# Recurrent gates in three rounded matmul passes, with part of the weight splitting moved from GpSimd to VectorE

### Which function is being tuned?

```python
def block_diag_linear(x, w, bias):
    b, l, _ = x.shape
    y = jnp.einsum('blnc,ncd->blnd', x.reshape(b, l, LRU_BLOCKS, LRU_BS), w)
    return y.reshape(b, l, D_RNN) + bias

def rg_lru_dir(xc, wa, ba, wx, bx, lam, h0):
    r = jax.nn.sigmoid(block_diag_linear(xc, wa, ba))
    ig = jax.nn.sigmoid(block_diag_linear(xc, wx, bx))
    log_a = -LRU_C * r * jax.nn.softplus(-lam)
    a = jnp.exp(log_a)
    mult = jnp.sqrt(-jnp.expm1(2.0 * log_a))
    return linear_scan(a, mult * (ig * xc), h0)

# in the layer
gate_in, x_in = jnp.split(h @ lru_w_in[o].astype(f32), 2, axis=-1)
xc = centred_dwconv(x_in, lru_conv_w[o].astype(f32), lru_conv_b[o].astype(f32))
h_f, s_f = rg_lru_dir(xc, ...)
h_b, s_b = rg_lru_dir(jnp.flip(xc, 1), ...)
mix = (jax.nn.gelu(gate_in) * (h_f + jnp.flip(h_b, 1))) @ lru_w_out[o].astype(f32)
```

### Which lines change?

In all blocks but the last, the gates' matmuls become three rounded passes. ScalarE makes the rounded copy `xc_hi`, and VectorE the low part `xc_lo`. GpSimd splits the gates' weights (`gate_hi`, `gate_lo`). For 14 of the projections' weight units (two ahead of the loop, twelve in it) GpSimd keeps the rounding and VectorE makes the low part (`weights_low`). The last block keeps its float32 gates. Cut to its core:

```diff
             def load_gates(b):
-                sp.wait_ge(mini_done, at(b, BLK_MINIS, AT_MIX[1].minis))
+                sp.wait_ge(gate_split, at(b, 1, 1))
...
-            with pool.Fori(outs + 1, AT_MLP[1].units // 2) as i:
+            blocks = AT_MIX[1].units // 2
+            with pool.Fori(outs + 1, blocks + 1) as i:
+                split(i, 0)
+                split(i, 1)
...
+            split_gates(0)
+            with pool.Fori(0, KT - 2) as b:
+                for s in range(2):
+                    pool.wait_ge(raw_landed[s], at(b, 16, 16 * (blocks + 2)))
+                    pool.wait_ge(unit_done, at(b, BLK_UNITS, 2 * (blocks + 1) + s - 1))
+                    pool.sem_inc(passed, 1)
+                    pool.tensor_copy(w_hi[:, s, :], w_raw[:, s, :]).then_inc(hi_done, 1)
+                pool.wait_ge(gate_landed, at(b, 64, 128))
+                pool.wait_ge(mini_done, at(b, BLK_MINIS, AT_MIX[1].minis + BLK_MINIS))
+                pool.sem_inc(passed, 1)
+                pool.tensor_copy(gate_hi[:], gate_w[:]).then_inc(gate_part_hi, 1)
+                pool.wait_ge(gate_part_hi, at(b, 1, 2))
+                pool.tensor_tensor(gate_lo[:], gate_w[:], gate_hi[:].bitcast(F32), ALU.subtract).then_inc(gate_split, 1)
+            high(blocks + KT - 1, 0)
+            high(blocks + KT - 1, 1)
...
                     if j == 0:
-                        pe.wait_ge(gate_landed, at(b, 64, 64))
-                        pe.wait_ge(xc_ready, b + 2)
-                    for c in range(BANKS):
-                        last_mm = pe.matmul(psum[:, s, c, 0:CH], gate_w[:, 2 * d + kind, :], xc[:, c * CH:(c + 1) * CH], start=True, stop=True)
+                        pe.wait_ge(gate_landed if last else gate_split, 64 * KT if last else at(b, 1, 2))
+                        pe.wait_ge(xc_ready if last else xc_split, b + 2 if last else at(b, 1, 1))
+                    passes = ((gate_w, xc),) if last else ((gate_hi, xc_hi), (gate_hi, xc_lo), (gate_lo, xc_hi))
+                    for n, (w, v) in enumerate(passes):
+                        for c in range(BANKS):
+                            last_mm = pe.matmul(psum[:, s, c, 0:CH], w[:, 2 * d + kind, :], v[:, c * CH:(c + 1) * CH],
+                                                start=(n == 0), stop=(n == len(passes) - 1))
...
+            def xc_high(b):
+                act.wait_ge(xc_ready, b + 2)
+                act.activation(xc_hi[:], xc[:], ACT.Copy).then_inc(xc_part_hi, 1)
...
+                if xc_next:
+                    xc_high(b + 1)
                 for d in range(2):
                     act.wait_ge(under_root, at(b, 2, d + 1))
...
             conv_bias(None, 0)
-            with act.Fori(0, KT - 1) as b:
-                lru_block(b, False)
+            xc_high(0)
+            with act.Fori(0, KT - 2) as b:
+                lru_block(b, False, True)
+            lru_block(KT - 2, False)
...
+            def xc_low(b):
+                dve.wait_ge(xc_part_hi, at(b, 1, 1))
+                dve.tensor_tensor(xc_lo[:], xc[:], xc_hi[:].bitcast(F32), ALU.subtract).then_inc(xc_split, 1)
...
+            def weights_low(b, unit):
+                s = unit % 2
+                dve.wait_ge(hi_done, at(b, BLK_UNITS, U0 + unit + 1))
+                dve.wait_ge(split_done, at(b, BLK_UNITS, U0 + unit + 2))
+                dve.tensor_tensor(w_lo[:, s, :], w_raw[:, s, :], w_hi[:, s, :].bitcast(F32), ALU.subtract).then_inc(split_done, 1)
...
                                              op0=ALU.subtract, op1=ALU.mult).then_inc(under_root, 1)
+                if more == 2:
+                    xc_low(b + 1)
                 if more:
                     output_gate(b, False)
+                    if more == 2:
+                        weights_low(b, 4)
...
                 if more == 2:
                     input_out(b + 2, b, BLK_NEXT_X, 3)
+                    weights_low(b, 5)
...
             input_out(0, None, 0, 0)
+            weights_low(None, 2)
             steps.enter(None, 6)
             convolution(0)
             steps.leave(1)
+            xc_low(0)
             input_out(1, None, 1, 1)
+            weights_low(None, 3)
```

More of the change, by code:

```diff
@@ L270, in build @@
         gate_w = sb("gate_w", [4, P], tables_at + 4 * 1160)
+        gate_at = tables_at + 4 * 2 * LAT
+        gate_hi = sb("gate_hi", [4, P], gate_at, F32R)
+        gate_lo = sb("gate_lo", [4, P], gate_at + 4 * 4 * P, F32R)
+        xc_hi = tile_at(9, "xc_hi", F32R)
+        xc_lo = sb("xc_lo", [TOK], mod_raw_at, F32R)
         raw_regions = raw_at
@@ L399, in build @@
         xc_ready = sem("xc_ready")
+        xc_part_hi = sem("xc_part_hi")
+        xc_split = sem("xc_split")
+        gate_part_hi = sem("gate_part_hi")
+        gate_split = sem("gate_split")
         gate_landed = sem("gate_landed")
@@ L686, in _ @@
             pool.nop().then_inc(split_done, 2)
+            pool.nop().then_inc(gate_split, 1)
             pool.memset(ones[:], 1.0).then_inc(ones_set, 1)
@@ L717, in _, with high, split_gates @@
             split(outs, 1)
-            with pool.Fori(outs + 1, AT_MLP[1].units // 2) as i:
+            blocks = AT_MIX[1].units // 2
+            def high(i, s):
+                pool.wait_ge(raw_landed[s], at(i, 16, 16))
+                pool.wait_ge(unit_done, i * 2 + (s - 1))
+                pool.sem_inc(passed, 1)
[3 more added lines that the diff above has]
+                split(i, 1)
+            def split_gates(b):
+                pool.wait_ge(gate_landed, at(b, 64, 64))
+                pool.wait_ge(mini_done, at(b, BLK_MINIS, AT_MIX[1].minis))
+                pool.sem_inc(passed, 1)
+                pool.tensor_copy(gate_hi[:], gate_w[:]).then_inc(gate_part_hi, 1)
+                pool.wait_ge(gate_part_hi, at(b, 1, 1))
+                pool.tensor_tensor(gate_lo[:], gate_w[:], gate_hi[:].bitcast(F32), ALU.subtract).then_inc(gate_split, 1)
[4 more added lines that the diff above has]
+                    pool.wait_ge(unit_done, at(b, BLK_UNITS, 2 * (blocks + 1) + s - 1))
+                    pool.sem_inc(passed, 1)
+                    pool.tensor_copy(w_hi[:, s, :], w_raw[:, s, :]).then_inc(hi_done, 1)
+                pool.wait_ge(gate_landed, at(b, 64, 128))
+                pool.wait_ge(mini_done, at(b, BLK_MINIS, AT_MIX[1].minis + BLK_MINIS))
+                pool.sem_inc(passed, 1)
+                pool.tensor_copy(gate_hi[:], gate_w[:]).then_inc(gate_part_hi, 1)
+                pool.wait_ge(gate_part_hi, at(b, 1, 2))
+                pool.tensor_tensor(gate_lo[:], gate_w[:], gate_hi[:].bitcast(F32), ALU.subtract).then_inc(gate_split, 1)
+            high(blocks + KT - 1, 0)
+            high(blocks + KT - 1, 1)
+            for s in range(2):
+                pool.wait_ge(split_done, AT_OUT[1].units + s + 2)
+                split(blocks + KT, s)
+            with pool.Fori(blocks + KT + 1, AT_MLP[1].units // 2) as i:
                 split(i, 0)
@@ L1594, in mix_high, with lru_block @@
                 act.activation(h_hi[:, k, 0:TOK], mix[:, k, :], ACT.Copy).then_inc(part_hi, 1)
-            def lru_block(b, last_block):
+            def lru_block(b, last_block, xc_next=False):
                 gate_items = LAST_GATES if last_block else BLK_GATES
```

### What did one profiled run look like?

The page is one execution under the profiler, slowest core; times in us unless marked ns, Lnnn a source line. Parts: engine busy times, 40 slices in busy tenths (PEclk is TensorE's granted clock), DMA queues, the critical chain, the costliest instruction groups (busy, mean ns, idle before and its releaser), DMA issues.

```text
span 2584.0 us, 42040 instructions
## 1 busy us (share of the span) xinstructions
PE 2525.7 (98%) x15122; PEld 2469.2 (96%) x15122; DVE 1793.5 (69%) x3174; ACT 796.5 (31%) x1266; POOL 786.6 (30%) x575
## 2 busy tenths in 40 slices
PE   8999999999999999999999999999999999999998
PEld 6999999899999999999999888889999999999997
DVE  6888878658576585675769899956756556656674
ACT  5333323222011011021124666723422422432323
POOL 1221212322222222222223112122445445545531
PEclk8999999999999999999999999999999999999999
DMA  6422222312222222222222211132111011111131
GB/s 249 160 72 69 87 78 68 131 50 66 66 74 73 65 82 64 76 70 65 80 66 80 96 41 41 29 142 80 40 49 49 32 49 49 34 47 49 41 123 74
DMA packets 261656, 190.71 MB, mean 74 GB/s; under 512 B 9286, under 2 KB 253766, under 8 KB 260295
## 3 DMA queue, kind: packets, MB, share of 16 engines
q1 hardware_dynamic: 260004, 174.71, 22.1%
q10 hardware_dynamic: 1570, 14.93, 1.4%
HBM read 170.20 MB, written 19.41 MB: 73 GB/s over the span
## 4 chain that ended last, share of the span: by engine, by line
PE 84%; DVE 11%; issue 2%; ACT 1%; DMA 1%; SPq 0%; POOL 0%; DVEq 0%; ACTq 0%; POOLq 0%
PE psum L810 67%; PE psum L1141 12%; DVE mod_sum L1759 2%; PE psum L1191 2%; PE psum L837 1%; DVE h_lo L1792 1%; DVE h_lo L1785 1%; DVE sumsq L1730 1%; DMA mod_raw<-in_mod_w 1%; DVE x L1816 1%; DVE sumsq L1801 1%; DVE mod_sum L1754 0%; DVE s_bwd L2172 0%; DVE v_raw L2215 0%; PE psum L1006 0%
## 5 line engine op out<-in xcount | busy, mean ns | idle before, releaser
L810 PE MATMUL psum<-h_hi,w_hi 128*128 128x384 f32 (+1 forms) x2880 | 672.1, 342 | 12.3 <-POOL w_lo L700 5.2
L810 PE MATMUL psum<-h_lo,w_hi 128*128 128x384 f32 (+1 forms) x2880 | 659.0, 337 | 0.0
L810 PE MATMUL psum<-h_hi,w_lo 128*128 128x384 f32 (+1 forms) x2880 | 658.9, 337 | 0.0
L810 PEld LDWEIGHTS psum<-h_hi,w_hi 128*128 128x128 f32 x2880 | 513.3, 189 | 26.2 <-issue 13.0
L698 POOL CAST w_hi<-w_raw 128x1024 fp32r<-128x1024 f32 x120 | 127.3, 1061 | 1306.8 <-PE psum L810 794.5
L810 PEld LDWEIGHTS psum<-h_lo,w_hi 128*128 128x128 f32 x2880 | 518.0, 189 | 0.0
L810 PEld LDWEIGHTS psum<-h_hi,w_lo 128*128 128x128 f32 x2880 | 517.5, 189 | 0.0
L1759 DVE SCALAR_TENSOR_TENSOR mod_sum<-mod_raw,cond,mod_sum 128x128 f32<-128x128 f32 x1120 | 333.7, 367 | 11.1 <-DMA mod_raw<-in_mod_w 2.3
L1816 DVE SCALAR_TENSOR_TENSOR x<-psum,mod,x 128x768 f32<-128x768 f32 (+2 forms) x264 | 145.8, 610 | 236.7 <-PE psum L810 236.7
L700 POOL TENSOR_TENSOR w_lo<-w_raw,w_hi 128x1024 fp32r<-128x1024 f32 x120 | 288.4, 2403 | 9.6
L1975 DVE TENSOR_TENSOR x<-x,psum 128x576 f32<-128x576 f32 x280 | 203.6, 752 | 104.4 <-PE psum L1141 104.1
(11 more groups left out here) (300 smaller groups left out, 3083.7 us busy)
## 6 DMA issues: line engine op xcount, KB each, us to landing
w_raw<-in_mlp_w SPq DMA_DIRECT2D x128, 512.0 KB, 4.1
mod_raw<-in_mod_w SPq DMA_DIRECT2D x160, 256.0 KB, 2.9
w_raw<-in_ab_w_in SPq DMA_DIRECT2D x24, 512.0 KB, 4.5
x_spill<-x ACTq DMA_DIRECT2D x2, 4608.0 KB, 14.5
w_raw<-in_lru_w_in SPq DMA_DIRECT2D x16, 512.0 KB, 4.5
x<-x_spill SPq DMA_DIRECT2D x2, 2880.0 KB, 9.5
x_old<-x_spill SPq DMA_DIRECT2D x8, 576.0 KB, 6.8
x_rows<-in_x_sample SPq DMA_DIRECT2D x8, 512.0 KB, 6.9
```

The lines of the kernel that those rows point to most:

```text
L810: mm = pe.matmul(psum[:, s, c, 0:end - c * CH], w, v[:, k, c * CH:end], start=(first and n == 0 and w is hi[k] and v is in_hi), stop=(last ...
```

### How fast was the old version?

| | before |
|---|---|
| median of 3 runs | 2583.0 us (2579.02 to 2586.45) |
| profiled execution | 2586.13 us, span 2584.0 us |
| mean granted TensorE clock | 0.992 |
| TensorE (PE) busy | 2525.7 us, 98% |
| VectorE (DVE) busy | 1793.5 us, 69% |
| ScalarE (ACT) busy | 796.5 us, 31% |
| GpSimd (POOL) busy | 786.6 us, 30% |

### What happened to the run time?

The edit hardly moved the run time (+0.33%).

The changed kernel took 2593.03 us (median of 8 runs, 2587.87 to 2599.41) against 2584.9 us for the kernel before: the ratio is 1.0033, with a 95% interval of 1.0022 to 1.0045. It is slower by about 8 us, which is clear of the noise.

A forecast was written before the change was run, and what follows sets the result against it. The prediction took TensorE and VectorE as both nearly full in the recurrent blocks, their waits keeping block length within half a microsecond. Adding 3 us at the start and about zero in seven blocks gave 2586 us, range 2578 to 2594.

The forecast's parts named there:

- TensorE's saving: Recurrent blocks: projections in three passes suggest gates 1.7 us shorter per block; only about 0.5 us collectable, TensorE's cycle about 33.0 us.
- The first gates: Start of the recurrent blocks: rounding and low part stand between convolution and gates(0), about 2.8 us on the path once.
- The move of the low parts: Recurrent blocks: moving GpSimd's low-part passes away returns about 4.1 us to VectorE, which takes on two weight low parts, 1.2 us each.
- VectorE's cycle: Recurrent blocks: 32.7 to 33.9 us, GpSimd's gate subtraction holding VectorE up to 1.2 us; block length kept within half a microsecond.
- only for the start: At the first gates: less granted clock may follow TensorE's idle time; no separate size given.
- The sum: Whole kernel: +3 us at the start, about zero in seven blocks, giving 2586 us.
- The other side: Seven blocks: GpSimd's gate pass does not hold VectorE, TensorE keeps 1.7 us each, about 2574 us; faster given 0.15.

### Why was the prediction right in its range, and which term was too small?

The forecast was 2586 us (2578 to 2594), 3 us over the 2583.0 us known then, and most likely no clear change; the kernel took 2593.03 us against 2584.9, 0.33% more. A block is measured here from one of VectorE's reads of the input projection to the next. The main cause is that the three-pass gates lengthen VectorE's chain in a block, by work and by standing still beside GpSimd's split of the gates' weights, past TensorE's, so that VectorE sets the pace. Blocks went from 33.34 to 34.20 us on average. When GpSimd's split of the gates' weights was taken out of the loop and the rest of the change kept (blocks 1 to 6 then used block 0's split weights), blocks fell to 32.9 us after the first, and the kernel took 2585.61 us, 0.9995 (0.9986 to 1.0004) of the kernel before.

- **TensorE's saving.** The prediction held that three passes need 1.7 us less per block than plain float32, but that only about 0.5 us can be collected, because the second gate waits for VectorE's read and the next projection for ScalarE's. Right: with the gate split out of the loop TensorE waited 0.17 us for the first and 0.68 us for the second, and blocks took 32.9 us against 33.3, so 0.35 us was collected.
- **The first gates.** It priced the rounding and low part ahead of the first gates at 2.8 us. The wait went from 0.49 to 3.08 us on the weight-load queue, and the first two reads of the input projection lay 11.39 instead of 8.99 us apart. With the first gates left in float32 the kernel took 2589.78 us, 1.0018 (1.0008 to 1.0027) of the kernel before. That is 3 us under the change, but the intervals overlap, and in the trace the later blocks were longer by 1.9 us together, so most of the 2.4 us did not come back there.
- **The move of the low parts.** It was to return about 4.1 us of VectorE's standstill for 2.4 us of work. Done alone it took 0.9992 (0.9982 to 1.0002) of the kernel before, with VectorE's waits per block up from 0.50 to 2.38 us: the saving was real, about 1.9 us, on an engine nothing waited for. With the move left out of the change, the kernel took 2593.34 us against 2593.03: no difference that the times show.
- **VectorE's cycle: the term that was too small.** It stood at 32.7 to 33.9 us, with the gate split holding VectorE for up to 1.2 us, and the sum took "about zero" for all blocks; six of them gave 5.2 us. The split did hold VectorE for 1.0 to 1.3 us (a pair of operations of 1.07 us took 2.06 to 2.37). What was left out is GpSimd's rounding of the projections' weights. In the kernel before it began just as VectorE read PSUM, and cost nothing. With VectorE behind, it met the subtraction for `xc_lo` (1.35 us became 2.19) and the end of a scan (0.40 became 1.23): another 1.67 us, in the long blocks. Distances after the change alternate between 33.0 to 33.7 and 34.9 us, against a forecast top of 33.9. With the gate split gone, `xc_lo` came first and the rounding waited instead. With the split moved from GpSimd to ScalarE and VectorE the kernel still took 2590.97 us, with blocks of 33.73: VectorE's part of the split, 0.69 us where it did not meet the rounding, took 1.53 beside it.
- **What followed the late VectorE.** TensorE waited 2.16 us for VectorE in every other block, its granted clock then fell to the lower level, 1.2 GHz, for 3 to 4 us (three matmuls took 0.96 us instead of 0.52), and the mean over those windows reads 0.95. The prediction had this only for the start, where the first gates after the wait of 2.76 us kept the full pace. It is a consequence and not the cause: with the first gates left in float32, blocks of 35.16 and 35.18 us ran at a granted clock of 1.00. What the low clock adds to the shorter blocks was not measured by itself; VectorE's convolution waited 0.39 us behind the slowed gates, where that gap is 0.30 us in blocks at the full clock.
- **The sum.** The reads of the input projection show +2.4 us at the start and +5.2 us in six blocks. The last block gives 2 back: VectorE had waited there 2.33 us for ScalarE before, and no longer did, beside smaller differences both ways. The traced stage is thus 5.4 us longer. The traced spans differ by 6.9 us, 1.3 of them behind the stage, and no cause for those is shown here; the medians' 8 us against 6.9 is within what executions vary.
- **Luck in the range.** The measured time lies 1 us below the top of the range, and the terms do not carry it there: 3 us at the start and half a microsecond in each of seven blocks add up to 6.5 us, against 8 measured. Had the forecast stood on these bounds, it would have ended at about 2589.5 us; the range held because it was wider than its terms.
- **The other side.** The case of about 2574 us, TensorE keeping 1.7 us in every block, did not come even with the gate split out of the loop and the first gates in float32: that kernel took 2582.02 us, 0.9984 (0.9975 to 0.9993) of the kernel before.

### What carries over to other kernels?

When two engines have nearly equal loads in a stage (here blocks of 33.3 us, in which VectorE waited 0.5 us for TensorE), cheaper work on one is worth only the small distance to the other, and any work, conversion or standstill that it brings to the other is paid as far as it exceeds that engine's slack (0.85 us of 1.53 was free where the split went to VectorE). Price a collision by what stands beside it after the change and not before: the same GpSimd pass cost VectorE nothing beside reads from PSUM, and nearly its own length beside operations that read two operands from SBUF. Splitting operands ahead of a first use delays it by the whole length of the split (2.4 us here), so the first tile may better keep the plain form; how much of the delay is paid depends on whether a later engine absorbs it.

### What did the runs show of the hardware?

- Which of the two engines waits is decided by the order of start: `xc_lo` beside GpSimd's rounding took 2.19 us when the rounding had started 0.27 us ahead of it (the rounding then took 1.25 us), or 1.35 us with the rounding stretched to 2.25. A schedule that moves by some tenths of a microsecond therefore moves 0.8 us from one engine to the other, and the blocks alternate.
- Twelve plain float32 products of 384 columns took 7.81 us of the chain before, 0.65 us each; three rounded passes of the same size take 0.52 us at the full clock. Three passes are thus cheaper on TensorE than plain float32, but only by a fifth.
